# Between the mixer and the feed-forward of a two-layer backbone: an activation buffer released behind the pooled half, low parts first, and a weight product moved ahead

## The chip, the cores and the metric

One Trainium2 chip, one core of it. The metric is device time in microseconds (us). The kernel before took 1907.08 us, the median of 3 runs from 1905.47 to 1907.67.

## The reference

Two layers over 256 latent tokens (`h_lat`) and 256 context tokens (`h_ctx`) of width 1024, in fp32. Layer 0 is a convolution and pooling mixer followed by a dense SwiGLU (width 2816), layer 1 is neighbourhood attention followed by top-2-of-8 experts. Cut to what the change touches:

```python
def adaln(cond, w, b):                       # w_mod: (1024, 6 * 1024) per layer
    m = jax.nn.silu(cond) @ w + b
    return m.reshape(m.shape[:-1] + (N_MOD, D_MODEL))

def conv_pool_mixer(h, w_in, conv_w, pool_w, pool_scale, w_out):
    u = h @ w_in
    gate_b, gate_c, val, pin = jnp.split(u, [D_CONV, 2 * D_CONV, 3 * D_CONV], axis=-1)
    y_conv = gate_b * short_conv(gate_c * val, conv_w)
    y_pool = multiscale_pool(pin, pool_w, pool_scale)
    return jnp.concatenate([y_conv, y_pool], axis=-1) @ w_out

h = h + m[:, 2] * conv_pool_mixer(modulate(rmsnorm(h, g_mix), m[:, 0], m[:, 1]), ...)
f = modulate(rmsnorm(h, g_ffn), m[:, 3], m[:, 4])
h = h + m[:, 5] * swiglu(f, w_gate, w_up, w_down)
```

## The kernel before, in words

Every fp32 product is split: an operand becomes a high part (`ACT.Copy` to a reduced fp32 form, on ScalarE, ACT) and a low part (raw minus high, on VectorE, DVE), and `three` (L1657 to L1661) issues three matmuls on TensorE (PE), high by high, low by high, high by low. Weights stream from HBM through two raw slots (`raw_gu`, 2 MB each, and `raw_d`, 1 MB each) on the queue of SyncE (SP), in the fixed order `RAW`. Each engine runs a program written out by hand; semaphores order them.

The names used below:

- **Units.** `w0(n)` is the n-th weight unit in `raw_gu`: 0 to 3 the mixer's input weights, 4 and 5 its output weights, 6 onwards the feed-forward's gate and up columns of step g = n - 6. `d0(g)` is the down weights of step g. There are 22 steps, 0 to 10 for the context tokens (stream 0), 11 to 21 for the latent ones (stream 1).
- **Modulation.** `mod_rows_of(q, bank)` (L1646) multiplies the conditioning columns by one 2 MB unit q of `w_mod`, in two halves: its first half (behind the wait on `gu_land00` in the rows of the built program below) needs the unit's first 1 MB, its second half (behind `gu_land01`) the other; the trace counts 16 matmuls for it, the built program 8. Units 10 to 23 are spread over the feed-forward steps (`MOD_AT`); unit 10 belongs to step 0. It stands in slot 0 of `raw_gu`.
- **Output product.** `out_rows(s, tt, nh, dst)` is one 128-token tile tt of stream s by half nh of the output weights: 8 blocks `kt` of three matmuls, the pooled blocks 4 to 7 first, then the convolution blocks 0 to 3. Pooled activations are `yp_hi`, `yp_lo`, which are the memory of `a_hi`, `a_lo`; the convolution's are in `hi_d`, `lo_d`.
- **Norms.** `norm(k)` (L1669) transposes the normed rows on PE, `norm_mod(k, ...)` (L983) applies scale and shift on DVE, `norm_hi(k)` (L623) writes `a_hi` on ACT, `norm_lo(k, ...)` (L998) writes `a_lo` on DVE. k = 2 is the context stream before the feed-forward, k = 3 the latent one.
- **Residuals.** `residual_tile(tt, s, ...)` (L1030, L1032) adds a tile to `h_all` and counts `res`.
- **Steps.** `up0(g, part)` is 24 matmuls of step g for token tile `part`, into bank `part` of `pg`; `f_h` counts DVE's products of gate and up (L1188), whose inputs come from ACT's SiLU (L706). After `up0(g + 1, 0)` PE transposes step g's hidden tile (L1838), does its unit of modulation, `up0(g + 1, 1)`, and then the 24 matmuls of the down product, which need the low part of the hidden tile (L1208).

At the end of the mixer PE issues `out_rows(1, 0, 1, ...)`, `out_rows(1, 1, 1, ...)`, `up0(0, 0)` and `up0(0, 1)`. `norm_hi(2)` on ACT waits for the whole of `out_rows(1, 1, 1)` (`gu_used`), since it overwrites the pooled activations. On DVE stand in a row: `norm_mod(2)`, `residual_tile(0, 1)`, `lo_down(d0(0))`, `norm_lo(2)`, `residual_tile(1, 1)`, `lo(w0(7))`, the statistics and rows of norm 3. SP's order there is: feed-forward step 1's columns, then

```python
                elif g == 1:
                    sp.wait_ge(res, C + 4)
```

then step 1's down weights (L393), then unit 10 of `w_mod` (L379), step 2's columns (L386), step 2's down weights, unit 11 of `w_mod`. The `res` count of that wait is `residual_tile(1, 1)`; all that stands behind it in the queue is issued after it.

Of the kernel before, what the change touches and what calls it, by code (L numbers as in the profile page):

```python
# [46 lines left out]
C = 3  # L47
# [3 lines left out]
SET_OF = {q: n for n, set_ in enumerate(MOD_SETS) for q in set_}  # L51
# [6 lines left out]
W_FFN = 6  # L58
# [3 lines left out]
MOD_AT = {g: 10 + g if g < 10 else 9 + g for g in range(15) if g != 10}  # L62
# [34 lines left out]
def w0(n):  # L97

    return Unit(n, RAW_W[n] % 2, RAW_W[n] // 2 + 1) if n < GU_L1 else gu1(n - GU_L1)
# [18 lines left out]
def d0(g):  # L118
    return Down(g, g % 2, g // 2 + 1)
# [5 lines left out]
def backbone(nc, x, c, ctx_in, c_ctx, w_mod, b_mod, g_mix, g_ffn, g_final, w_in, conv_w, pool_w,  # L125
# [3 lines left out]
    with stack:  # L129
# [8 lines left out]
        def sem(name, owner=None):  # L138
            s = stack.enter_context(nc.semaphore(name))
            if owner:  # L140
                owned[owner].append(s)
            return s
# [112 lines left out]
        ptr, pm = turn_mix[:, 0, :], turn_mix[:, 1, :]  # L255
# [21 lines left out]
        u_mm = sem("u_mm", "pe"); u_ev = sem("u_ev", "dve")  # L277
        m_diff = sem("m_diff", "dve"); m_pool = sem("m_pool", "pe"); yp_set = sem("yp_set", "dve"); yc_set = sem("yc_set", "dve")
        yp_h = sem("yp_h", "act"); yp_l = sem("yp_l", "dve"); yc_h = sem("yc_h", "act"); yc_l = sem("yc_l", "dve")
        yc_done = sem("yc_done", "pe")  # L280
        g_dg = sem("g_dg", "dve"); g_mm = sem("g_mm", "pe"); g_ev = sem("g_ev", "act")
        res = sem("res", "dve"); y_tile = sem("y_tile", "pe")
        f_sil = sem("f_sil", "act"); f_h = sem("f_h", "dve")
# [292 lines left out]
        def _(act):  # L576
# [116 lines left out]
            stream_stats(2, 0, 1)  # L693
            hi(w0(6))
            hi_down(d0(0))
            act.wait_ge(gu_used, C + W_FFN)
            norm_hi(2)
            hi(w0(7))
            stream_stats(3, 1, 2)
# [113 lines left out]
            for q in range(2, 4):  # L813
                act.wait_ge(n_tr, C + 4 * NORM_FFN + q + 1)
                for kk in range(2):
                    kt = 2 * q + kk
# [93 lines left out]
            for n in range(4):  # L910
                nh, tt = n // 2, n % 2
# [12 lines left out]
        def _(dve):  # L924
# [29 lines left out]
            def lo_down(u):  # L954
                dve.wait_ge(d_hi, u.n + (C + 1))
                dve.tensor_tensor(lo_d[:, u.slot, :, :], raw_d[:, u.slot, :, :], hi_d[:, u.slot, :, :].bitcast(F32),  # L956
                                  ALU.subtract).then_inc(d_lo, 1)
# [38 lines left out]
            def norm_lo(k, q, hi_, lo_):  # L996
                dve.wait_ge(n_hi, k * 4 + (C + q + 1))
                dve.tensor_tensor(lo_, aT[:, 2 * q:2 * q + 2, :], hi_.bitcast(F32), ALU.subtract).then_inc(n_lo, 1)  # L998
# [171 lines left out]
                norm_mod(2, q, 0, 1, 0, turned_mix[q])  # L1170
            dve.wait_ge(y_tile, C + 2)
            residual_tile(0, 1, pair_of(pg, 0), grows[1])
            lo_down(d0(0))
            for q in range(4):
                k = slice(2 * q, 2 * q + 2)
                norm_lo(2, q, a_hi[:, k, :], a_lo[:, k, :])
            dve.wait_ge(gu_used, C + W_FFN)
            residual_tile(1, 1, pair_of(py, 0), grows[1])
            lo(w0(7))
# [412 lines left out]
            for n in range(4):  # L1592
                nh, tt = n // 2, n % 2
# [33 lines left out]
        def _(pe):  # L1627
# [8 lines left out]
            def mod_rows_of(q, bank):  # L1636

                slot, uses = RAW_M[q] % 2, RAW_M[q] // 2 + 1
                set_ = MOD_SETS[SET_OF[q]]
                u = set_.index(q)  # L1640
                a = LEAD - NS * u
                for kt in range(KD):
                    if kt % 4 == 0:
                        pe.wait_ge(gu_land[slot][kt // 4], uses * 32)
                    j = kt % 4
                    mm = pe.matmul(bank[32 * j:32 * j + 32, :], silp[:, a + 32 * kt:a + 32 * kt + 32], raw_gu[:, slot, kt, :],  # L1646
                                   start=kt < 4 and u == 0, stop=kt >= 4 and u == len(set_) - 1)
                mm.then_inc(mod_mm, 1)
# [8 lines left out]
            def three(dst, a, b, first, last):  # L1657

                pe.matmul(dst, a[0], b[0], start=first, stop=False)  # L1659
                pe.matmul(dst, a[1], b[0], start=False, stop=False)  # L1660
                return pe.matmul(dst, a[0], b[1], start=False, stop=last)  # L1661
# [17 lines left out]
            def wcols(u, kt, a, z):  # L1679
                return hi_gu[:, u.slot, kt, a:z], lo_gu[:, u.slot, kt, a:z]  # L1680
# [62 lines left out]
            for n in range(4):  # L1743
                pe.wait_ge(gu_lo, C + 2 * n + 2)
                for m in range(4):
# [5 lines left out]
                    for kt in range(KD):  # L1751
                        wait_a(None if e else 1, kt)
                        mm = three(pg[:, m % 2, :], wcols(w0(n), kt, m * P, m * P + P), (a_mix_hi[:, kt, :], a_mix_lo[:, kt, :]),
                                   kt == 0, kt == KD - 1)
# [3 lines left out]
                    if e == 7:  # L1758
# [3 lines left out]
                        for g in range(4):  # L1762
                            mm = pe.matmul(py[:, g, :], poolw[:, g, :], pin[:, g, :], start=True, stop=True)
# [9 lines left out]
            def out_rows(s, tt, nh, dst):  # L1773
                pe.wait_ge(gu_lo, C + 2 * (4 + nh) + 2)
                row = s * T + tt * P
                for n, kt in enumerate((4, 5, 6, 7, 0, 1, 2, 3)):
                    if kt >= 4:
                        pe.wait_ge(yp_l, C + kt - 3)
                        y_ = (yp_hi[:, kt - 4, row:row + P], yp_lo[:, kt - 4, row:row + P])
                    else:  # L1780
                        pe.wait_ge(yc_l, C + kt + 1)
                        y_ = (yc_hi[:, kt, row:row + P], yc_lo[:, kt, row:row + P])
                    mm = three(dst, y_, wcols(w0(4 + nh), kt, 0, UC), n == 0, n == KD - 1)
                return mm

            out_rows(0, 0, 0, py[:, 0, :])
# [28 lines left out]
            for g in range(FF0):  # L1815
                if 16 <= g < 20:
                    pe.wait_ge(ada_ev, C + len(MOD_SETS))
                    pe.wait_ge(n_xn, C + 10)
                    if g > 16:
                        pe.wait_ge(n_a, C + g)  # L1820
                    for kk in range(2):
                        for tt in range(TT):
                            kt = 2 * (g - 16) + kk
                            mm = pe.transpose(pm[:, kk * T + tt * P:kk * T + tt * P + P], xn[:, tt, kt * P:kt * P + P], ident[:, :])
                    mm.then_inc(n_tr, 1)
                if g + 1 < FF0:
                    up0(g + 1, 0)
                if g == 0:
                    pe.wait_ge(res, C + 4)
                    norm(3)  # L1830
                pe.wait_ge(f_h, C + g + 1)
                if g:
                    pe.wait_ge(f_lo, C + g)
                if g == STEPS0:
                    pe.wait_ge(g_ev, C + 3)
                for f in range(2):
                    for t in range(TT):
                        mm = pe.transpose(ptr[:, (f * TT + t) * P:(f * TT + t) * P + P], hnat[:, t, f * P:f * P + P], ident[:, :])  # L1838
                mm.then_inc(f_tr, 1)
                if g in MOD_AT:  # L1840
                    q = MOD_AT[g]
                    pe.wait_ge(ada_ev, C + SET_OF[q])
                    if q == 10:
                        pe.wait_ge(n_a, C + 12)
                    mod_rows_of(q, pm)
                if g + 1 < FF0:
                    up0(g + 1, 1)
                if g in MOD_AT and MOD_AT[g] == MOD_SETS[SET_OF[MOD_AT[g]]][-1]:
                    mod_fold(SET_OF[MOD_AT[g]], mod_rows_ffn, pm)
                pe.wait_ge(f_lo, C + g + 1)  # L1850
                if g % STEPS0 == STEPS0 - 1:
                    if g < STEPS0:
                        pe.wait_ge(ada_ev, C + 9)
                    else:
                        pe.wait_ge(n_a, C + 20)
                    gate_rows(2 + g // STEPS0)
                pe.wait_ge(d_lo, C + g + 1)
                if g == 0:
                    pe.wait_ge(n_a, C + 16)
                if g == STEPS0:  # L1860
                    pe.wait_ge(res, C + 6)
                for t in range(TT):
                    for nh in range(2):
                        for f in range(2):
                            mm = three(py[:, 2 * t + nh, :], (hT_hi[:, f, t * P:t * P + P], hT_lo[:, f, t * P:t * P + P]),
                                       (hi_d[:, g % 2, f, nh * 512:nh * 512 + 512], lo_d[:, g % 2, f, nh * 512:nh * 512 + 512]),
                                       g % STEPS0 == 0 and f == 0, g % STEPS0 == STEPS0 - 1 and f == 1)
                    if t == 0 and g % STEPS0 == STEPS0 - 1:
                        mm.then_inc(y_tile, 1)
                mm.then_inc(d_used, 1)  # L1870
# [72 lines left out]
            for kt in range(KD):  # L1943
# [3 lines left out]
                mm = pe.matmul(ptr[g32:g32 + 32, 0:T], wr[:, kt, :], aT[:, kt, :], start=kt < 4, stop=kt >= 4)  # L1947
            mm.then_inc(r_lt, 1)
            pe.wait_ge(r_lc, C + 1)
            for tt in range(TT):  # L1950
                mm = pe.matmul(pm[:, tt * NE:tt * NE + NE], hnat[:, 0, tt * P:tt * P + P], foldE[:, :], start=True, stop=True)
# [4 lines left out]
            for dst, terms in ((32, ((tri, 0),)), (40, ((ones, 0), (tri, 1))), (48, ((ones, 0), (ones, 1)))):  # L1956
                for n, (m_, tt) in enumerate(terms):
                    mm = pe.matmul(pm[:, dst:dst + NE], m_, route[:, tt, :], start=n == 0, stop=n == len(terms) - 1)
# [194 lines left out]
            for n in range(4):  # L2153
                nh, tt = n // 2, n % 2
                bank = (py[:, 0, :], py[:, 1, :], pg[:, 0, :], pg[:, 1, :])[n]
                if nh == 0:
                    pe.wait_ge(j_ylo, final + (C + 1))
                    pe.matmul(bank, back[:, tt, :], y_hi[:, 0:512], start=True, stop=False)
                    mm = pe.matmul(bank, back[:, tt, :], y_lo[:, 0:512], start=False, stop=True)
# [27 lines left out]
```

## Time and profile before

| | |
|---|---|
| median of 3 runs | 1907.08 us (1905.47 to 1907.67) |
| profiled execution, its own time | 1907.58 us |
| its span in the trace | 1905.7 us |
| PE busy | 1841.8 us, 97% of the span |
| DVE, ACT busy | 1329.8 us, 1038.2 us |
| mean HBM rate | 274 GB/s |

The time of an execution is its span and some 1.9 us around it. Busy time of PE is that of pipelined matmuls whose ends are modelled, so the gaps between them and the chain of work that ended last say more than the share. The places of this text are given in us from the start of the span: the mixer ends near 208, the steps of the feed-forward run from there to about 640.

### The profile page before, as it was taken

How to read it: one execution, taken by the hardware profiler on the slowest of the kernel's cores; microseconds unless marked ns; L12 is line 12 of the kernel's file. 1: busy time of each engine (PE TensorE's matmuls, PEld its weight loads, DVE VectorE, ACT ScalarE, POOL GpSimd, SP SyncE). 2: the span in 40 equal slices, each digit the busy share in tenths (PEclk: the TensorE clock that was granted, in tenths of full speed). 3: DMA queues.
4: the chain of work that ended last, by engine and by line, in shares of the span. 5: the costliest groups of instructions: out<-in, count | busy, mean ns of one | idle time of the engine just before them, and what ended most of it. 6: DMA issues, size and time to landing. Idle time of an engine off the chain costs nothing.

```text
span 1905.7 us, 26019 instructions
## 1 busy us (share of the span) xinstructions
PE 1841.8 (97%) x9713; PEld 1482.0 (78%) x9713; DVE 1329.8 (70%) x1263; ACT 1038.2 (54%) x886; POOL 49.2 (3%) x48
## 2 busy tenths in 40 slices
PE   5999999999999999979999999999999999999997
PEld 2678777777788897768877777888888888888886
DVE  4454644355555445668876668889899899888996
ACT  3232424333434345547665547667677676776764
POOL 0000021000000001200000000000000000000000
PEclk8899999999999999989999999999999999999999
DMA  9653498876854354258967779999999899999993
GB/s 325 243 190 110 144 331 300 298 269 228 281 176 154 133 178 132 56 211 316 379 224 266 271 249 354 376 335 381 356 351 371 320 387 357 343 375 339 372 351 147
DMA packets 271962, 523.19 MB, mean 275 GB/s; under 512 B 32258, under 2 KB 78016, under 8 KB 271872
## 3 DMA queue, kind: packets, MB, share of 16 engines
q1 hardware_dynamic: 270656, 517.91, 76.2%
q0 software_dynamic: 1216, 4.02, 0.5%
q8 instruction: 64, 1.05, 0.2%
q14 instruction: 26, 0.21, 0.0%
HBM read 516.83 MB, written 5.04 MB: 274 GB/s over the span
## 4 chain that ended last, share of the span: by engine, by line
PE 90%; DVE 4%; DMA 2%; issue 1%; ACT 1%; SPq 1%; DVEq 1%; POOL 0%; ACTq 0%
PE pg L1659 18%; PE pg L1661 18%; PE pg L1660 18%; PE py L1659 8%; PE py L1660 8%; PE py L1661 8%; PE turn_mix L1646 2%; PE py L1966 2%; PE turn_mix L2029 1%; PE turn_mix L1990 1%; DVE lo_gu L948 1%; DVE scr L983 1%; PE py L2004 1%; DMA raw_gu<-in_w_mod_dram 1%; PE turn_mix L1713 1%
## 5 line engine op out<-in xcount | busy, mean ns | idle before, releaser
L948 DVE TENSOR_TENSOR lo_gu<-raw_gu,hi_gu 128x2048 fp32r<-128x2048 f32 x302 | 681.0, 2289 | 221.3 <-ACT hi_gu L584 220.7
L584 ACT ACTIVATE hi_gu<-raw_gu 128x2048 fp32r<-128x2048 f32 x302 | 564.6, 1908 | 149.2 <-DMA raw_gu<-in_w_ff_up_dram 70.7
L1659 PE MATMUL pg<-hi_gu,a_hi 128*128 128x512 f32 x1256 | 503.8, 401 | 8.7 <-issue 3.8
L1661 PE MATMUL pg<-lo_gu,a_hi 128*128 128x512 f32 x1256 | 491.4, 391 | 0.0
L1660 PE MATMUL pg<-hi_gu,a_lo 128*128 128x512 f32 x1256 | 490.9, 391 | 0.0
L956 DVE TENSOR_TENSOR lo_d<-raw_d,hi_d 128x2048 fp32r<-128x2048 f32 x132 | 301.6, 2285 | 85.2 <-ACT hi_d L599 85.2
L599 ACT ACTIVATE hi_d<-raw_d 128x2048 fp32r<-128x2048 f32 x132 | 252.3, 1912 | 174.8 <-PE py L1661 107.7
L1659 PEld LDWEIGHTS pg<-hi_gu,a_hi 128*128 128x128 f32 x1256 | 236.7, 188 | 74.7 <-issue 25.7
L1661 PEld LDWEIGHTS pg<-lo_gu,a_hi 128*128 128x128 f32 x1256 | 236.3, 188 | 51.5
L1660 PEld LDWEIGHTS pg<-hi_gu,a_lo 128*128 128x128 f32 x1256 | 237.1, 189 | 46.5 <-issue 0.5
L1659 PE MATMUL py<-hi_d,hT 128*128 128x512 f32 x616 | 242.0, 393 | 0.2 <-DVE hT L1208 0.2
L1661 PE MATMUL py<-lo_d,hT 128*128 128x512 f32 x616 | 239.8, 389 | 0.0
L1660 PE MATMUL py<-hi_d,hT 128*128 128x512 f32 x616 | 239.7, 389 | 0.0
L1659 PEld LDWEIGHTS py<-hi_d,hT 128*128 128x128 f32 x616 | 115.7, 188 | 24.8 <-issue 0.8
L1661 PEld LDWEIGHTS py<-lo_d,hT 128*128 128x128 f32 x616 | 115.6, 188 | 24.3
L1660 PEld LDWEIGHTS py<-hi_d,hT 128*128 128x128 f32 x616 | 115.7, 188 | 24.0 <-issue 0.5
L874 ACT ACTIVATE hidden<-pg 128x512 f32<-128x512 f32 x56 | 33.5, 598 | 107.8 <-PE pg L1661 107.8
L1659 PE MATMUL pg<-hi_d,hi_gu 128*128 128x512 f32 x128 | 52.5, 410 | 12.7 <-DVE lo_d L998 12.7
L706 ACT ACTIVATE hidden<-pg 128x256 f32<-128x256 f32 x44 | 14.5, 381 | 80.6 <-PE pg L1661 80.6
L1659 PE MATMUL pg<-a_hi,hi_gu 128*128 128x256 f32 x192 | 54.4, 283 | 1.6 <-DVE a_lo L1023 1.6
L1660 PE MATMUL pg<-a_hi,lo_gu 128*128 128x256 f32 x192 | 54.3, 283 | 0.0
L1661 PE MATMUL pg<-a_lo,hi_gu 128*128 128x256 f32 x192 | 54.3, 283 | 0.0
(327 smaller groups left out, 1744.1 us busy)
## 6 DMA issues: line engine op xcount, KB each, us to landing
raw_gu<-in_we_gate_dram SPq DMA_DIRECT2D x224, 512.0 KB, 5.4
raw_gu<-in_we_up_dram SPq DMA_DIRECT2D x224, 512.0 KB, 6.4
raw_d<-in_we_down_dram SPq DMA_DIRECT2D x112, 1024.0 KB, 6.7
raw_gu<-in_w_mod_dram SPq DMA_DIRECT2D x96, 512.0 KB, 5.7
raw_gu<-in_w_ff_gate_dram SPq DMA_DIRECT2D x44, 512.0 KB, 7.6
raw_gu<-in_w_ff_up_dram SPq DMA_DIRECT2D x44, 512.0 KB, 8.4
raw_d<-in_w_ff_down_dram SPq DMA_DIRECT2D x22, 1024.0 KB, 10.3
raw_gu<-in_w_qkv_dram SPq DMA_DIRECT2D x40, 512.0 KB, 4.6
```

The costliest lines, as they stand in the source:

```text
L584: act.activation(dst[:, 4 * h:4 * h + 4, :], raw_gu[:, u.raw_slot, 4 * h:4 * h + 4, :], ACT.Copy).then_inc(gu_hi, 1)
L599: act.activation(hi_d[:, u.slot, :, :], raw_d[:, u.slot, :, :], ACT.Copy).then_inc(d_hi, 1)
L874: act.activation(hid, pg[:, 0, :], ACT.Silu).then_inc(f_sil, 1)
L948: dve.tensor_tensor(lo_[:, k, :], raw_gu[:, u.raw_slot, k, :], hi_[:, k, :].bitcast(F32), ALU.subtract).then_inc(gu_lo, 1)
L956: dve.tensor_tensor(lo_d[:, u.slot, :, :], raw_d[:, u.slot, :, :], hi_d[:, u.slot, :, :].bitcast(F32), ALU.subtract).then_inc(d_lo, 1)
L983: return dve.tensor_scalar(dst, src, gs, sh, ALU.mult, ALU.add)
L1646: mm = pe.matmul(bank[32 * j:32 * j + 32, :], silp[:, a + 32 * kt:a + 32 * kt + 32], raw_gu[:, slot, kt, :], start=kt < 4 and u == 0, stop ...
L1659: pe.matmul(dst, a[0], b[0], start=first, stop=False)
L1660: pe.matmul(dst, a[1], b[0], start=False, stop=False)
L1661: return pe.matmul(dst, a[0], b[1], start=False, stop=last)
L1713: mm = pe.matmul(turn_mix[:, kt // 4, (kt % 4) * P:(kt % 4) * P + P], gcol[:, kt:kt + 1].to_broadcast([P, P]), ident[:, :], start=True, st ...
L1966: mm = pe.matmul(bank[:, (kt % 4) * P:(kt % 4) * P + P], xn[:, tt, kt * P:kt * P + P], pick[:, tt, :], start=tt == 0, stop=tt == TT - 1)
```

## The change

It has three parts. (1) A new semaphore `yp_used` counts when PE has read the last pooled block (`kt == 7`, the fourth of eight) of `out_rows(1, 1, 1)`, and `norm_hi(2)` waits for it in place of the end of that product. (2) On DVE `norm_lo(2)` stands ahead of `lo_down(d0(0))`. (3) On PE `mod_rows_of(10, pm)` stands ahead of `up0(1, 0)` at step 0, where it stood behind the transposes of step 0's hidden tile.

```diff
-        yc_done = sem("yc_done", "pe")
+        yc_done = sem("yc_done", "pe"); yp_used = sem("yp_used", "pe")
...
             hi_down(d0(0))
-            act.wait_ge(gu_used, C + W_FFN)
+            act.wait_ge(yp_used, C + 1)
             norm_hi(2)
...
             residual_tile(0, 1, pair_of(pg, 0), grows[1])
-            lo_down(d0(0))
             for q in range(4):
                 k = slice(2 * q, 2 * q + 2)
                 norm_lo(2, q, a_hi[:, k, :], a_lo[:, k, :])
+            lo_down(d0(0))
...
                     mm = three(dst, y_, wcols(w0(4 + nh), kt, 0, UC), n == 0, n == KD - 1)
+                    if (s, tt, nh, kt) == (1, 1, 1, 7):
+                        mm.then_inc(yp_used, 1)
...
+                if g == 0:
+                    pe.wait_ge(ada_ev, C + SET_OF[MOD_AT[0]])
+                    pe.wait_ge(n_a, C + 12)
+                    mod_rows_of(MOD_AT[0], pm)
                 if g + 1 < FF0:
                     up0(g + 1, 0)
...
-                if g in MOD_AT:
+                if g and g in MOD_AT:
                     q = MOD_AT[g]
                     pe.wait_ge(ada_ev, C + SET_OF[q])
-                    if q == 10:
-                        pe.wait_ge(n_a, C + 12)
                     mod_rows_of(q, pm)
```

On PE, at the start of the step loop, between `up0(0, 1)` and `up0(1, 0)` (whose first matmul is the row with `gu_lo,f_h`):

```order
 L1660 MATMUL pg<-hi_gu,a_lo 128x512
 L1661 MATMUL pg<-lo_gu,a_hi 128x512
+L1646 MATMUL turn_mix<-raw_gu,late 32x512 [waits gu_land00,n_a,ada_ev]
+L1646 MATMUL turn_mix<-raw_gu,late 32x512 x3
+L1646 MATMUL turn_mix<-raw_gu,late 32x512 [waits gu_land01]
+L1646 MATMUL turn_mix<-raw_gu,late 32x512 x3
 L1659 MATMUL pg<-hi_gu,a_hi 128x512 [waits gu_lo,f_h]
 L1660 MATMUL pg<-hi_gu,a_lo 128x512
```

Unit 10's product, with its two waits for a landing, now stands in front of step 1's first half.

On PE, after the transposes of norm 3 and of step 0's hidden tile (L1838 before is L1844 after), ahead of `up0(1, 1)`:

```order
 L1669 MATMUL py<-ident,scr 128x128 x7
-L1838 MATMUL turn_mix<-ident,hidden 128x128 [waits f_h]
-L1838 MATMUL turn_mix<-ident,hidden 128x128 x3
-L1646 MATMUL turn_mix<-raw_gu,late 32x512 [waits gu_land00,n_a,ada_ev]
-L1646 MATMUL turn_mix<-raw_gu,late 32x512 x3
-L1646 MATMUL turn_mix<-raw_gu,late 32x512 [waits gu_land01]
-L1646 MATMUL turn_mix<-raw_gu,late 32x512 x3
+L1844 MATMUL turn_mix<-ident,hidden 128x128 [waits f_h]
+L1844 MATMUL turn_mix<-ident,hidden 128x128 x3
 L1659 MATMUL pg<-hi_gu,a_hi 128x512 [waits f_h]
```

The product is gone from there; the rest keeps its order.

On DVE, between the two residual tiles of stream 1:

```order
 L1030 TENSOR_TENSOR scr<-pg,raw_d 128x1024 [waits y_tile]
 L1032 TENSOR_TENSOR h_all<-h_all,scr 128x1024
-L956 TENSOR_TENSOR lo_d<-raw_d,hi_d 128x2048 [waits d_hi]
 L998 TENSOR_TENSOR a_lo<-scr,a_hi 128x512 [waits n_hi] x4
+L956 TENSOR_TENSOR lo_d<-raw_d,hi_d 128x2048 [waits d_hi]
 L1030 TENSOR_TENSOR scr<-py,raw_d 128x1024 [waits gu_used]
 L1032 TENSOR_TENSOR h_all<-h_all,scr 128x1024
```

The low part of the down weights changed places with the four low parts of the activations; both stand ahead of the second residual tile as before. ACT keeps its order, with the new semaphore in one wait, and SP's and POOL's queues are the same.

## Rows read from the trace of the kernel before

**Rows 1.** The page: PE's busy time; shares of the chain that ended last.

```profile
PE 1841.8 (97%) x9713; PEld 1482.0 (78%) x9713; DVE 1329.8 (70%) x1263; ACT 1038.2 (54%) x886; POOL 49.2 (3%) x48
PE 90%; DVE 4%; DMA 2%; issue 1%; ACT 1%; SPq 1%; DVEq 1%; POOL 0%; ACTq 0%
```

**Rows 2.** Busy time by stretch; PEclk is the granted share of 2.4 GHz.

```profile
core 0: us, PE busy (x) PEld busy (x) DVE busy (x) ACT busy (x) POOL busy (x), PEclk, DMA share, GB/s
208.30:211.20 2.90, 0.04 (x1) 0.07 (x1) 2.90 (x3) 2.89 (x5) 0.00 (x0) 0.93 0.00 0
211.20:214.20 3.00, 3.00 (x7) 2.41 (x8) 2.92 (x5) 3.00 (x3) 0.00 (x0) 0.50 0.00 0
```

**Rows 3.** PE in order of time: start, duration, idle before with its releaser.

```profile
205.17 0.39 PE L1661 MATMUL py<-lo_gu,a_hi 128*128 128x512 f32 x1
207.89 0.39 PE L1661 MATMUL py<-lo_gu,hi_d 128*128 128x512 f32 x1
211.16 0.77 PE L1659 MATMUL pg<-hi_gu,a_hi 128*128 128x512 f32 x1 [2.88 <-DVE a_lo L998]
223.37 0.39 PE L1661 MATMUL pg<-lo_gu,a_hi 128*128 128x512 f32 x1
225.30 0.50 PE L1659 MATMUL pg<-hi_gu,a_hi 128*128 128x512 f32 x1 [1.54 <-DVE hidden L1188]
```

**Rows 4.** DVE in order of time, 208.1 to 222.7.

```profile
208.13 2.28 DVE L956 TENSOR_TENSOR lo_d<-raw_d,hi_d 128x2048 fp32r<-128x2048 f32 x1
210.33 2.49 DVE L998 TENSOR_TENSOR a_lo<-scr,a_hi 128x512 fp32r<-128x512 f32 x4
...
214.03 1.23 DVE L1032 TENSOR_TENSOR h_all<-h_all,scr 128x1024 f32<-128x1024 f32 x1
...
221.20 1.42 DVE L1006 TENSOR_SCALAR scr<-h_all,st 128x1024 f32<-128x1024 f32 x2
```

**Rows 5.** ACT in order of time: `norm_hi(2)`.

```profile
208.31 2.19 ACT L623 ACTIVATE a_hi<-scr 128x512 fp32r<-128x512 f32 x4 [7.07 <-PE py L1661]
```

**Rows 6.** SP's queue in order of time: its DMA issues.

```profile
215.28 0.37 SPq L393 DMA_DIRECT2D raw_d<-in_w_ff_down_dram  x1
215.69 2.30 SPq L379 DMA_DIRECT2D raw_gu<-in_w_mod_dram  x4
```

**Rows 7.** DMA of 216.0 to 225.8; unit 10's second and fourth issue (216.2, 217.46), us to landing.

```profile
DMA packets 1699, 3.49 MB, mean 356 GB/s; under 512 B 80, under 2 KB 419, under 8 KB 1699
...
raw_gu<-in_w_mod_dram SPq DMA_DIRECT2D x1, 512.0 KB, 6.9
...
raw_gu<-in_w_mod_dram SPq DMA_DIRECT2D x1, 512.0 KB, 8.3
```

**Rows 8.** PE in order of time, 230.9 to 241.

```profile
230.92 1.91 PE L1669 MATMUL py<-ident,scr 128*128 128x128 f32 x16
...
233.19 1.92 PE L1646 MATMUL turn_mix<-raw_gu,late 128*32 128x512 f32 x16
...
240.98 0.50 PE L1659 MATMUL py<-hi_d,hT 128*128 128x512 f32 x1 [0.19 <-DVE hT L1208]
```

**Rows 9.** DVE in order of time: norm 3 to the low part of `hT`.

```profile
232.21 3.71 DVE L983 TENSOR_SCALAR scr<-py,gsT,modT 128x256 f32<-128x256 f32 x8 [6.97 <-PE py L1669]
...
240.24 0.69 DVE L1208 TENSOR_TENSOR hT<-turn_mix,hT 128x512 fp32r<-128x512 f32 x1
```

**Rows 10.** PE busy by stretch, the steps after step 0.

```profile
225.30:640.00 414.70, 412.33 (x2049) 326.10 (x2050) 203.27 (x178) 161.20 (x153) 22.09 (x22) 1.00 0.72 248
```

**Rows 11.** Two other idle stretches of PE, and the granted clock behind each.

```profile
842.59 1.24 PE L1958 MATMUL turn_mix<-poolw,late 128*128 128x8 f32 x5 [2.38 <-DVEq L1363]
842.60:845.60 3.00, 2.29 (x10) 2.19 (x10) 1.54 (x9) 1.23 (x1) 0.00 (x0) 0.50 1.05 419
853.33 0.47 PE L1659 MATMUL pg<-hi_gu,a_hi 128*128 128x512 f32 x1 [2.11 <-issue]
853.40:856.40 3.00, 3.00 (x14) 2.44 (x14) 2.90 (x3) 1.19 (x1) 0.00 (x0) 1.00 0.00 0
```

## The prediction, made before the changed kernel ran

> **What bounds the kernel now.** I read the page first. PE is busy for 1841.8 us and carries 90% of the chain that ended last [rows 1]: whatever delays PE delays the end, and whatever fills one of its few gaps gains at most that gap. So I went to the gaps around the change, by PE in order of time [rows 3]. There are two. The first lies between the mixer's last matmul, which starts at 207.89 and ends 0.39 later at 208.28, and `up0(0, 0)` at 211.16: 2.88 us, ended by DVE's `norm_lo(2)`. The stretches [rows 2] add what that row does not say: behind the gap PE was granted half of its clock (1.2 of 2.4 GHz) for the 3.0 us from 211.2 to 214.2, in which 7 matmuls ran. At full clock those 3.0 us of work take 1.5, so the gap costs another 1.5 us. The second gap is the 1.54 us before `up0(1, 0)` at 225.30, ended by the product of gate and up.
>
> Then the engines that end these gaps. DVE had no pause from 208.13 to the second residual tile, which ends at 214.03 + 1.23 = 215.26 [rows 4]. ACT's `norm_hi(2)` began at 208.31, as the mixer's last product ended [rows 5]. Last SP's queue [rows 6]: its first issue after the mixer is at 215.28, 0.02 us after that residual tile, and unit 10 of `w_mod` is issued behind it, in four pieces from 215.69. From 225.30 to 640 PE is busy for 412.33 of 414.70 us [rows 10], so in the steps that follow nothing can take up a delay. What PE's start of step 0's down product, at 240.98 [rows 8], gains or loses is what the kernel gains or loses.
>
> **Part 1, the earlier release.** The last pooled block of `out_rows(1, 1, 1)` is 12 matmuls from its end; the 12th before last starts at 205.17 and ends at 205.56 [rows 3]. `norm_hi(2)` then takes its 2.19 us from about 205.6 to 207.8 instead of 208.31 to 210.50 [rows 5]. This alone moves nothing: DVE reaches `norm_lo(2)` only at 210.33, behind the low part of the down weights.
>
> **Part 2, the swapped low parts.** With `a_hi` complete by 207.8, `norm_lo(2)` can start where that low part stood, at 208.13 instead of 210.33. The first of its four pieces (2.49 / 4 = 0.62 us) ends at 208.75; before, it ended at 210.95 and PE began at 211.16, 0.21 us later. PE begins at 208.96: 2.2 us are gained, and the gap shrinks to 0.7 us. The later pieces come every 0.62 us, while PE takes six matmuls to use one. A gap of 1.54 us left the clock alone (24 matmuls from 225.30 to 230.92, 0.23 us each, [rows 3, 8]), so the 1.5 us at half clock go too. PE ends `up0(0, 1)` at 223.76 - 3.7 = 220.1. The displaced low part of the down weights is needed at 240.98 and costs nothing. And `residual_tile(1, 1)` does not move: 2.28 and 2.49 us stand ahead of it in either order, so it still ends at 215.26.
>
> **Part 3, unit 10 ahead of `up0(1, 0)`.** The idea fits PE's second gap: 1.85 us of work [rows 8] into a wait. But its data are tied to that residual tile through SP's queue. The order there is 1 MB of down weights at 215.28, then unit 10. Its second piece, issued at 216.2, landed 6.9 us later, at 223.1, and completes the first half; its fourth, issued at 217.46, landed 8.3 us later, at 225.8 [rows 7]. From 216.0 to 225.8 the queue moved 3.49 MB at 356 GB/s, about all of this load, so it is transfer and not latency. Before, PE needed unit 10 at 233.19 [rows 8], 7.4 us after it had landed. After, PE is there at 220.1 and stands until 223.1, does half of the product (0.93 us), stands again until 225.8, does the rest, and starts `up0(1, 0)` at 225.8 + 0.93 = 226.7 instead of 225.30. **The move costs 1.4 us, with the 3.7 us gained before it already inside.** Queued behind it on PE are `up0(1, 0)` and norm 3, for which DVE waits. The product of gate and up is no longer in the way: DVE ends norm 3's rows at 222.6 [rows 4] and needs 0.76 us more.
>
> **What it gives back later: nothing.** The place that unit 10 leaves, 233.19 to 235.05, looks like a gain of 1.85 us. But the down product waits for DVE, whose chain runs from norm 3: transposes at 230.92 [rows 8], DVE's norm at 232.21, the low part of `hT` at 240.24 [rows 9], PE at 240.98 with 0.19 us of idling. The chain is 240.98 - 230.92 = 10.06 us, whatever PE does meanwhile. The 1.85 us become idling: 0.19 + 1.85 = 2.0 us ahead of the down product.
>
> **The clock.** PE will stand for 5.7 us between 220.1 and 225.8 with 0.93 us of work in it. A gap of 2.88 us was enough for half clock [rows 2, 3], so I expect such a stretch behind 225.8. The trace has no pair of gaps like this one, so its price is bounded: 0 below, and above, as one stretch like that at 211.2, 1.5 us. I take 1.5, since the standing is longer than in that row. It delays norm 3, so it counts in full. The 2.0 us gap ahead of the down product is less sure: behind 2.38 us the clock was halved, behind 2.11 us and 1.54 us it was full [rows 3, 11]. Its price is 0 or 1.5 us; the rows split evenly, and I take 0.8.
>
> **The sum**: 1.4 (landing) + 1.5 (first stretch) + 0.8 (second) = +3.7 us. On the profiled execution's own 1907.58 us that is 1911.3; that execution lies 0.5 us above the median of 1907.08, so by the median it is 1910.8. I say 1911.0. A measurement of this kernel tells some 0.2% from no change, which is 3.8 us: the forecast lies just at that bound.
>
> **Rivals.**
>
> *The rows come in time, and it is not slower.* If unit 10 had landed before 221.3, PE would do it inside its wait and start `up0(1, 0)` about 0.2 us behind the product of gate and up, at 222.6 + 0.76 + 0.2 = 223.6, 1.7 us earlier than 225.30: 1907.1 - 1.7 = 1905.4. The point from which it decides is a landing of the second half at 225.30 - 0.93 = 224.4; before that the change gains, after it it loses. Against it: SP's issue hangs on 215.26, and nothing in the change moves that or the 3 MB. What could help is a faster transfer than 356 GB/s. The Trainium skill ("DMA: Bandwidth & Descriptors", the section on bandwidth) gives 425 GB/s for 16 MB transfers; at that rate, an estimate from that page, the 3.1 MB would take 7.4 instead of 8.8 us, landing at 224.4, and the sum would lose its first term. The row's 356 GB/s is this very transfer, and the sum goes by it. Chance 0.06.
>
> *The gate binds but the clock stays.* Only the landing counts: +1.4, 1908.5. For it: 0.93 us of work break the standing. Against it: each row with 2.38 us or more of idling fell. Chance 0.1.
>
> *The delay is absorbed later.* Unit 11's issue waits for unit 10's product, so its transfer leaves SP some 7 us earlier and makes room in the queue for the steps behind it. For a gain PE would have to wait for a landing there, and in 414.7 us it idles 2.4 [rows 10]. Result 1907.1. Chance 0.05.
>
> *Both clock stretches in full.* The stretch at 211.2 began inside the gap: a mean of 0.93 over the 2.9 us before it [rows 2] is some 0.4 us at half clock, in which PE did nothing. Had PE been at work for all of the 3.4 us, they would have cost 1.7. Twice that: +1.4 + 1.7 + 1.7 = +4.8, 1911.9; this is the upper half of the forecast.
>
> **How the numbers follow.** The forecast (gate, and half clock behind it) has 0.79. Within it the second stretch is there (1911.5 to 1912.5, slower by over 0.2%) or not (1909.8 to 1910.8, within 0.2%), about evenly. The range reaches from the rival without clock loss, 1908.3, to 1913.0. Slower by over 0.2%: 0.45, the half of the forecast with both stretches and a little more. Within: 0.51, the other half with all three rivals. Faster by over 0.2%, 1903.3 or less, has no mechanism; the best case is 1905.4; 0.04 is left for what I have not seen.
>
> **What the profile of the changed kernel would show.** Part 1: `norm_hi(2)` starts at 205.6. Part 2: `norm_lo(2)` from 208.1, PE's gap before `up0(0, 0)` 0.7 us and full clock from 211 to 214. Part 3: SP's issue still at 215.3; PE idle ahead of L1646 by some 3 us, released by the DMA of `w_mod`, and again by 1.8 us in the middle of it; `up0(1, 0)` at 226.7 or later; half clock in the 3 us behind 225.8; norm 3 at 232.4 to 234; the down product about 10.1 us after it, with 2 us of idling; from there all of the trace later by the same amount. The prediction is wrong if SP's issue comes earlier than 215.3, if PE does not wait at L1646, or if the down product starts less than 10 us after norm 3.

## The result and the profile after

| | before | changed |
|---|---|---|
| median of 14 runs | 1906.94 us (1903.22 to 1909.18) | 1910.28 us (1908.73 to 1916.9) |
| profiled execution, its own time | 1907.58 us | 1911.25 us |
| its span | 1905.7 us | 1908.9 us |

The ratio is 1.0019, with a 95% interval of 1.0012 to 1.0027: 3.6 us slower, between 2.3 and 5.1 (the two medians lie 3.3 us apart). The forecast was 1911.0 us in a range of 1908.3 to 1913.0.

The chain that ended last names the mechanism by itself. These are its pieces from the mixer's end on in the changed kernel (start, us, what), with PE's and DVE's many small pieces left out:

```profile
213.48 1.24 DVE h_all L1032
...
214.73 0.37 SPq L393
215.14 0.47 SPq L379
...
216.83 8.39 DMA raw_gu<-in_w_mod_dram
...
225.26 1.93 PE turn_mix L1646 x8
...
235.58 3.56 DVE scr L983 x8
...
243.69 0.61 DVE hT L1208
```

It runs from the second residual tile through SP's queue and an 8.39 us transfer into the second half of unit 10's product, and from norm 3 over DVE to the down product. In the kernel before, the chain there was PE's work and DVE's with one 0.39 us piece of ACT's, without SP or a transfer.

The starts of PE (start, duration, idle before and its releaser) answer to [rows 3, 8]:

```profile
208.41 0.47 PE L1659 MATMUL pg<-hi_gu,a_hi 128*128 128x512 f32 x1 [0.67 <-DVE a_lo L998]
222.63 1.06 PE L1646 MATMUL turn_mix<-raw_gu,late 128*32 128x512 f32 x8 [3.07 <-DMA raw_gu<-in_w_mod_dram]
225.26 1.93 PE L1646 MATMUL turn_mix<-raw_gu,late 128*32 128x512 f32 x8 [1.56 <-DMA raw_gu<-in_w_mod_dram]
234.28 1.91 PE L1669 MATMUL py<-ident,scr 128*128 128x128 f32 x16
...
244.34 0.79 PE L1659 MATMUL py<-hi_d,hT 128*128 128x512 f32 x1 [2.22 <-DVE hT L1208]
```

All of this execution runs 0.54 us ahead of the one before already at the mixer's end (207.74 against 208.28), so I count from there. The feed-forward starts 0.67 us behind it instead of 2.88. Then PE stands 3.07 us ahead of unit 10's product and 1.56 us in the middle of it. Norm 3 comes at 26.5 us instead of 22.6, the down product at 36.6 instead of 32.7.

The granted clock (PEclk, the share of 2.4 GHz) by stretch, to set beside [rows 2]:

```profile
core 0: us, PE busy (x) PEld busy (x) DVE busy (x) ACT busy (x) POOL busy (x), PEclk, DMA share, GB/s
208.40:211.40 3.00, 3.00 (x13) 2.49 (x14) 3.00 (x4) 3.00 (x2) 0.00 (x0) 1.00 0.00 0
...
223.70:225.20 1.50, 0.00 (x0) 0.00 (x0) 0.00 (x0) 0.00 (x0) 0.00 (x0) 0.50 1.06 365
225.30:230.40 5.10, 5.10 (x16) 2.76 (x17) 0.00 (x0) 2.15 (x2) 0.00 (x0) 0.50 1.12 355
230.50:234.20 3.70, 3.70 (x17) 3.02 (x17) 0.00 (x0) 1.46 (x1) 0.00 (x0) 1.00 1.03 398
244.40:247.40 3.00, 3.00 (x7) 2.42 (x8) 3.00 (x3) 0.67 (x1) 0.72 (x2) 0.50 0.96 280
247.60:640.00 392.40, 390.22 (x1919) 308.32 (x1918) 191.99 (x164) 152.67 (x145) 13.95 (x17) 1.00 0.71 245
745.00:755.00 10.00, 7.31 (x41) 5.33 (x41) 4.32 (x11) 5.19 (x9) 4.75 (x2) 1.00 0.29 60
```

Half clock is gone behind the first gap. It came back inside the second wait for unit 10, where PE still stood, and held to 230.4: 1.5 us of it cost nothing, the next 5.1 us slowed work. It came again for at least 3.0 us behind the gap ahead of the down product. From 247.6 to 640 PE idles 2.2 us, as before [rows 10]: nothing is given back there.

ACT, DVE and SP, for [rows 4 to 6]:

```profile
205.05 2.20 ACT L623 ACTIVATE a_hi<-scr 128x512 fp32r<-128x512 f32 x4 [4.36 <-PE py L1661]
```

```profile
207.57 2.49 DVE L998 TENSOR_TENSOR a_lo<-scr,a_hi 128x512 fp32r<-128x512 f32 x4
209.98 2.28 DVE L956 TENSOR_TENSOR lo_d<-raw_d,hi_d 128x2048 fp32r<-128x2048 f32 x1
...
213.48 1.23 DVE L1032 TENSOR_TENSOR h_all<-h_all,scr 128x1024 f32<-128x1024 f32 x1
```

```profile
214.73 0.37 SPq L393 DMA_DIRECT2D raw_d<-in_w_ff_down_dram  x1
215.14 2.21 SPq L379 DMA_DIRECT2D raw_gu<-in_w_mod_dram  x4
...
227.25 1.91 SPq L379 DMA_DIRECT2D raw_gu<-in_w_mod_dram  x4
```

Counted from the mixer's end, the high parts start 2.7 us earlier (205.05 is 2.69 us ahead of it, 208.31 was 0.03 us behind), the low parts where the down weights' stood, and the second residual tile ends 7.0 us after the mixer's end, as before (215.26 - 208.28). SP issues 0.02 us later. Unit 11 is issued at 227.25 instead of 235.18, 7.4 us earlier counted from the mixer's end, and no gain from it shows in the steps that follow.

### The profile page after: what moved, and what is told of

Its sections match the earlier page's. It is cut to its first block, busy times and chain, and to the rows that moved or that the text cites. A ratio compares the mean times of both kernels' runs of the same rounds, so it can differ in the third digit from the quotient of the medians.

```text
span 1908.9 us, 26020 instructions
## 1 busy us (share of the span) xinstructions
PE 1842.3 (97%) x9713; PEld 1482.3 (78%) x9713; DVE 1330.1 (70%) x1263; ACT 1037.8 (54%) x886; POOL 47.0 (2%) x48
## 4 chain that ended last, share of the span: by engine, by line
PE 89%; DVE 4%; DMA 2%; issue 1%; SPq 1%; ACT 1%; DVEq 1%; POOL 0%; ACTq 0%
PE pg L1659 18%; PE pg L1661 17%; PE pg L1660 17%; PE py L1659 8%; PE py L1660 8%; PE py L1661 8%; PE turn_mix L1646 2%; PE py L1970 2%; PE turn_mix L2033 1%; PE turn_mix L1994 1%; DMA raw_gu<-in_w_mod_dram 1%; DVE lo_gu L948 1%; DVE scr L983 1%; PE py L2008 1%; SPq L425 1%
```

## The experiments

A total of this kernel scatters: the medians of before, measured three more times, were 1906.97, 1907.26 and 1907.42 us, with single runs from 1901.8 to 1912.8. The stretches at half clock are part of it. In the attention and expert layers, which no edit touches, they fall differently: from 745 to 755 us the mean clock was 0.83 in the profile of before and 1.00 in the changed one (above), which for 10 us is 10 x 0.17 = 1.7 us. So each experiment is read in two ways: by its ratio with the 95% bounds, and by the time from the end of the mixer's last matmul to the start of step 0's down product, called the **crossing** here: 32.7 us before, 36.6 after. A crossing comes from one profiled execution, with whatever stretches of half clock fell in it. That matters most for before: its gap of 2.88 us stands in two of the experiments too, with full clock behind it, so 1.5 us of the 32.7 are not there in every execution.

| kernel | crossing, us | against before | ratio to before (95%) |
|---|---|---|---|
| before | 32.7 | | |
| changed | 36.6 | +3.9 | 1.0019 (1.0012 to 1.0027) |
| changed, profiled again | 36.4 | +3.7 | |
| parts 1 and 2 | 32.3 | -0.4 | 1.0008 (1.0000 to 1.0017) |
| part 2 alone | 33.1 | +0.4 | 1.0009 (0.9997 to 1.0021) |
| part 3 alone | 34.1 | +1.4 | 1.0003 (0.9994 to 1.0012) |
| changed, wait filled | 34.1 | +1.4 | 1.0016 (1.0005 to 1.0027) |
| before, unit 10 issued first | 31.2 | -1.5 | 0.9996 (0.9983 to 1.0009) |
| changed, unit 10 issued first | 30.7 | -2.0 | 0.9988 (0.9977 to 0.9998) |
| changed, unit 10 issued first, DVE's chain split | 28.3 | -4.4 | 0.9975 (0.9966 to 0.9984) |
| changed, unit 10 issued first, norm 3 ahead | 27.0 | -5.7 | **0.9965 (0.9954 to 0.9976)** |
| unit 10 issued first, norm 3 ahead, product unmoved | 29.0 | -3.7 | 0.9987 (0.9978 to 0.9996) |
| parts 1 and 2, norm 3 ahead | 29.4 | -3.3 | 0.9981 (0.9971 to 0.9991) |

### Parts 1 and 2 alone

```diff
-                if g == 0:
-                    pe.wait_ge(ada_ev, C + SET_OF[MOD_AT[0]])
-                    pe.wait_ge(n_a, C + 12)
-                    mod_rows_of(MOD_AT[0], pm)
...
-                if g and g in MOD_AT:
+                if g in MOD_AT:
```

> The changed kernel with unit 10's product back behind the transposes (parts 1 and 2 alone). Theory (the landing of unit 10 and the clock behind the wait for it cost the time): PE starts the feed-forward 2.2 us and ends its first step's columns 3.6 us earlier than before, then waits for the product of gate and up, so that norm 3 starts 1.7 us earlier and the down product of step 0 as well; where the 3.5 us wait halves the clock, up to 1.7 us of that are lost again. Total 0 to 1.7 us below before. Rival (the release and the swap themselves do the harm): as slow as the changed kernel, about 3 us above before.

PE in order of time, with the first matmuls of the feed-forward and of step 1, norm 3, and the down product:

```profile
210.15 0.47 PE L1659 MATMUL pg<-hi_gu,a_hi 128*128 128x512 f32 x1 [0.67 <-DVE a_lo L998]
...
224.53 0.50 PE L1659 MATMUL pg<-hi_gu,a_hi 128*128 128x512 f32 x1 [3.22 <-DVE hidden L1188]
...
231.69 1.91 PE L1669 MATMUL py<-ident,scr 128*128 128x128 f32 x16
...
241.75 0.50 PE L1659 MATMUL py<-hi_d,hT 128*128 128x512 f32 x1 [0.19 <-DVE hT L1208]
```

Without part 3 the crossing is below before's, which refutes the rival that the release and the swap did the harm. But it is only 0.4 us below. Of the 3.7 us gained ahead of it, 1.7 went into a longer wait for the product of gate and up (3.22 us instead of 1.54). Another 1.5 went with the clock, which was granted at half from 225.3 to 228.7: step 1's 24 matmuls took 231.69 - 224.53 = 7.16 us instead of the 5.62 of [rows 3, 8]. The total says no gain, or up to 0.17% of loss; I expected 0 to 1.7 us of gain, and the total missed that. The crossing doesn't explain a loss; what the rest of the total is stays open within the scatter.

### Part 2 alone

The same kernel with the wait of `norm_hi(2)` as it was:

```diff
-            act.wait_ge(yp_used, C + 1)
+            act.wait_ge(gu_used, C + W_FFN)
```

> The kernel before with the two low parts swapped on DVE and nothing else (part 2 alone). Theory: the high parts come as before, the first at 0.6 us after the mixer's end, so PE starts the feed-forward about 1.4 us after it, 1.5 us earlier than before and 0.7 us later than with the release as well; the end of the gap no longer halves the clock. Total 0 to 1.5 us below before. Rival (the release is what moves the start): start 2.9 us after the mixer's end as before.

```profile
210.39 0.47 PE L1659 MATMUL pg<-hi_gu,a_hi 128*128 128x512 f32 x1 [1.54 <-DVE a_lo L998]
```

The first gap was 1.54 us: the swap is worth 1.3 of the 2.2 us, the release the other 0.9 (expected 1.5 and 0.7). The rival, that the release alone moves the start, is out. It too ended in a longer wait at step 1 (3.25 us) with half clock behind it, crossing 33.1, 0.4 above before. The total is not told from before, and the gain of 0 to 1.5 us that I expected does not show.

### Part 3 alone

The kernel before with the third part of the change only.

> The kernel before with unit 10's product moved alone (part 3, without the earlier start). Theory: the first half of the product runs at once behind the first step's columns at 223.8, the second waits for the landing at 225.8, so PE idles about 1 us there, the clock stays, norm 3 starts at about 232.3 and the down product 10.1 us later: 1.4 us above before, or up to 3.1 where the 2 us gap ahead of the down product halves the clock. Rival (the move is free, only its combination with the earlier start hurts): norm 3 no later than before, total within 0.5 us of before.

```profile
209.78 0.47 PE L1659 MATMUL pg<-hi_gu,a_hi 128*128 128x512 f32 x1 [2.89 <-DVE a_lo L998]
...
221.69 1.07 PE L1646 MATMUL turn_mix<-raw_gu,late 128*32 128x512 f32 x8 [0.79 <-DMA raw_gu<-in_w_mod_dram]
224.33 1.06 PE L1646 MATMUL turn_mix<-raw_gu,late 128*32 128x512 f32 x8 [1.57 <-DMA raw_gu<-in_w_mod_dram]
...
241.00 0.50 PE L1659 MATMUL py<-hi_d,hT 128*128 128x512 f32 x1 [2.24 <-DVE hT L1208]
```

The mixer ended at 206.89 here, and the second half of unit 10's product began 17.4 us later; in the changed kernel it was 17.5. The landing does not care when PE comes. The crossing is 1.4 us above before, the forecast's first term to the tenth, and the 2.24 us gap ahead of the down product is there. In this execution the 2.89 us gap at the start left the clock full, where a gap of 2.88 us halved it in the kernel before [rows 2, 3]. PE came 1.5 us earlier to unit 10 for it, and that too was only a longer wait. So the agreement to the tenth is in part luck: the 1.4 is counted from an execution of before with half clock behind its first gap. Counted from one with full clock there (crossing 31.2, below) the landing costs 2.9 us. The total is not told from before; it fits +1.4 as well as 0.

### The wait filled

Spare matmuls, whose result nobody reads, in the changed kernel's two waits:

```diff
+            def keep_busy(count):
+                for _ in range(count):
+                    pe.matmul(py[:, 0, :], a_hi[:, 0, 0:P], hi_gu[:, 1, 0, :], start=True, stop=True)
...
                 for kt in range(KD):
+                    if q == 10 and kt == 4:
+                        keep_busy(6)
...
                     pe.wait_ge(n_a, C + 12)
+                    pe.wait_ge(res, C + 4)
+                    pe.wait_ge(gu_lo, C + 2 * (W_FFN + 1) + 2)
+                    keep_busy(12)
                     mod_rows_of(MOD_AT[0], pm)
```

> The changed kernel with 12 spare matmuls in PE's wait ahead of unit 10's product and 6 in the middle of it, whose result nobody reads; they end before the two landings. Theory (part of the loss is the clock behind the standing): the landings and the waits' ends stay, the clock is full behind 225.8, norm 3 starts at about 232.4 instead of 234.8 counted from the same mixer end, total 2 to 3 us below the changed kernel and 1.4 to 3 us above before. Rival (the clock has no part, all is the landing and the chain behind it): total as the changed kernel, within 0.5 us.

The clock, and PE in order of time:

```profile
226.00:231.00 5.00, 5.00 (x26) 3.46 (x27) 0.00 (x0) 2.09 (x2) 0.00 (x0) 1.00 1.11 353
```

```profile
223.20 1.06 PE L1652 MATMUL turn_mix<-raw_gu,late 128*32 128x512 f32 x8 [0.16 <-DMA raw_gu<-in_w_mod_dram]
225.92 1.06 PE L1652 MATMUL turn_mix<-raw_gu,late 128*32 128x512 f32 x8
232.50 1.91 PE L1675 MATMUL py<-ident,scr 128*128 128x128 f32 x16
...
242.55 0.50 PE L1665 MATMUL py<-hi_d,hT 128*128 128x512 f32 x1 [2.24 <-DVE hT L1208]
```

From the second half's start to norm 3 it takes 232.50 - 225.92 = 6.58 us; in the changed kernel 234.28 - 225.26 = 9.02. The same product half and 24 matmuls in both, 2.4 us apart: this is the price of the clock behind the wait, paid back by 18 matmuls that compute nothing. The crossing, 34.1, is that of part 3 alone. The evidence is one execution at full clock with the wait filled, against two at half clock without. In the total I expected 2 to 3 us below the changed kernel; the medians differ by 1.4 and the bounds of the two ratios overlap, so the total alone shows nothing here.

### Unit 10 issued first

In SP's queue, step 1's down weights (with their wait for the residual tile) behind unit 10 instead of ahead of it:

```diff
                 elif g == 1:
-                    sp.wait_ge(res, C + 4)
+                    return
...
                     load_raw(r, wm[n // 12][n % 12])
+                    if n == 10:
+                        sp.wait_ge(res, C + 4)
+                        sp.dma_start(raw_d[:, 1, :, :], dw[1]).then_inc(d_land[1], 16)
```

> The changed kernel with unit 10 of w_mod issued ahead of step 1's down weights, so that SP does not hold it behind the second residual tile. Theory: unit 10 lands before 212, PE does its product inside the wait for gate and up without idling ahead of it, step 1's first half starts at 223.6 (1.7 us before the place in the kernel before), the down product at about 239.3 with 2 us of idling ahead of it; total 0 to 1.7 us below before, some 4 us below the changed kernel. Rival (the harm is the order on PE, whatever the landing): total as the changed kernel.

```profile
219.94 1.92 PE L1649 MATMUL turn_mix<-raw_gu,late 128*32 128x512 f32 x16
223.22 0.50 PE L1662 MATMUL pg<-hi_gu,a_hi 128*128 128x512 f32 x1 [1.36 <-DVE hidden L1191]
228.80 1.91 PE L1672 MATMUL py<-ident,scr 128*128 128x128 f32 x16
...
238.86 0.50 PE L1662 MATMUL py<-hi_d,hT 128*128 128x512 f32 x1 [2.22 <-DVE hT L1211]
```

Unit 10's 16 matmuls run at once, with no wait ahead of them or in the middle, and 1.36 us are left of the wait for gate and up. Same order on PE, other landing: 5.9 us less than in the changed kernel, ratio 0.9988 against 1.0019, bounds apart. This decides against the rival that the order on PE is the harm. And 238.86 - 228.80 = 10.06 us: DVE's chain behind norm 3 is untouched. Against parts 1 and 2 alone the moved product does not start step 1 any earlier: it starts 15.05 us after the mixer's end in both. What is gained there, 7.16 - 5.58 = 1.6 us, is the clock, which stayed full with work in the wait.

The control, the same edit to the kernel before:

> The kernel before with unit 10 of w_mod issued ahead of step 1's down weights and nothing else. Theory: in the kernel before PE reads unit 10 some 7 us after its landing, so an earlier landing changes nothing: down product 32.7 us after the mixer's end, or 1.4 less where the clock stays full behind the first gap; total within 1 us of before. Rival (the earlier transfer helps by itself, through the queue): total 2 us or more below before.

Ratio 0.9996, with 1 inside its bounds: where nobody waits for unit 10, no worth of an earlier landing shows. The crossing was 31.2; the 1.5 us below before are the first gap (2.87 us) without half clock behind it in this execution, as in part 3 alone.

### DVE's chain split, and norm 3 ahead

Both start from the kernel with unit 10 issued first. The one moves norm 3's scale and shift on DVE behind two low parts that don't need it:

```diff
-                if g == 0:
-                    for q in range(4):
-                        norm_mod(3, q, 0, 1, 1, py[:, q, :])
...
                 if g + 1 < FF0:
                     lo_down(d0(g + 1))
+                if g == 0:
+                    for q in range(4):
+                        norm_mod(3, q, 0, 1, 1, py[:, q, :])
```

> The kernel with unit 10 issued first, and on DVE at step 0 the low parts of step 2's first half and of step 1's down weights ahead of norm 3's scale and shift instead of behind them. Theory (DVE's chain behind norm 3 holds the down product and is why the place that unit 10 left gives nothing): the chain shortens by the two instructions of 2.28 us, PE's 2.2 us gap ahead of the down product closes, which then starts some 28.5 us after the mixer's end instead of 30.7 (32.7 in the kernel before); total 4 us below before. Rival (the down product waits for something else, such as ACT's high parts or a landing): start and gap as with unit 10 first alone.

The other moves norm 3's transposes on PE:

```diff
+                if g == 0:
+                    pe.wait_ge(res, C + 4)
+                    norm(3)
                 if g + 1 < FF0:
                     up0(g + 1, 0)
-                if g == 0:
-                    pe.wait_ge(res, C + 4)
-                    norm(3)
```

> The kernel with unit 10 issued first, and on PE norm 3's transposes ahead of step 1's first half instead of behind it. Theory: the transposes fill what is left of the wait for gate and up, DVE's chain begins 5.6 us earlier and no longer decides, and the down product starts 27 to 27.5 us after the mixer's end with no gap ahead of it; total 5 to 6 us below before. Rival (norm 3's rows come too late and the transposes only push the wait): start at 28.5 or later, total no lower than with the split chain.

PE in order of time, first of the split chain, then of norm 3 ahead:

```profile
231.54 1.91 PE L1672 MATMUL py<-ident,scr 128*128 128x128 f32 x16
...
239.22 0.39 PE L1662 MATMUL py<-hi_d,hT 128*128 128x512 f32 x1
```

```profile
208.93 0.47 PE L1662 MATMUL pg<-hi_gu,a_hi 128*128 128x512 f32 x1 [0.67 <-DVE a_lo L1001]
...
220.00 1.92 PE L1649 MATMUL turn_mix<-raw_gu,late 128*32 128x512 f32 x16
222.07 1.94 PE L1672 MATMUL py<-ident,scr 128*128 128x128 f32 x16
...
235.25 0.39 PE L1662 MATMUL py<-hi_d,hT 128*128 128x512 f32 x1
```

With the chain split, norm 3 to the down product is 7.68 us instead of 10.06, and the gap ahead of the down product is gone: it was DVE's order that made unit 10's old place worthless. The crossing is 28.3, 28.5 expected. With norm 3 ahead, PE is busy for 26.13 of the 26.9 us of the crossing, and the 0.67 us at its start are the only gap above 0.2 us. The crossing is 27.0, as expected. It is the fastest kernel here: 1900.55 us, 0.35% below before.

### What the move is worth once its data are early

The fastest kernel with unit 10's product back in its old place:

> As the kernel with unit 10 issued first and norm 3's transposes ahead, but with unit 10's product back behind the transposes of the hidden tile. Theory (with its data early, the moved product fills a wait and is worth what it fills): PE waits some 1.7 us for norm 3's rows instead of 0, and carries the 1.85 us later, so the down product starts 28.5 to 28.8 us after the mixer's end instead of 27.0; total 1.5 to 1.9 us above the kernel with both. Rival (the move never matters): start at 27.0, same total.

Crossing 29.0 against 27.0, total 1904.67 us (ratio 0.9987 against 0.9965, bounds just apart). So the moved product is worth 2.0 us by the crossing, about its own 1.85, where its data are there and DVE's chain does not decide. The totals differ by some 4 us where I expected 1.5 to 1.9; the crossing explains half of that, and the rest stays open. I expected 28.5 to 28.8 for the crossing, since I had the wait for norm 3's rows at 1.7 us and it was 1.98.

Parts 1 and 2 with norm 3 ahead, and SP's queue as it was:

> Parts 1 and 2 with norm 3's transposes ahead of step 1's first half, and neither the moved product nor the earlier issue of unit 10. Theory: unit 10, landed at 17.5 us after the mixer's end, is read at about 22 and holds nothing; start of the down product as in the kernel with the earlier issue, 28.5 to 28.8 us after the mixer's end, total 3.5 to 4.5 us below before. Rival (the earlier issue is needed here too, since step 2's first half lands late and DVE waits for it): the down product at 30 or later.

Crossing 29.4, total 1903.66 us, 3.6 us below before by its ratio of 0.9981. The expected total held; the crossing is 0.6 to 0.9 us above what I gave, with a 2.01 us wait for norm 3's rows instead of 1.7 and 0.17 us ahead of the down product. The earlier issue is not needed here: read behind the transposes, unit 10 has landed.

### The changed kernel again

> The changed kernel once more, for its clock. Theory (the gate is fixed, the clock's stretches fall differently from execution to execution): unit 10's second half again 17.5 us after the mixer's end, the first matmul of step 1 0.9 to 1.9 us behind it, norm 3 between 25.0 and 26.6 us after the mixer's end, the down product 10.06 us behind norm 3. Rival (the clock falls the same way each time): norm 3 at 26.55 as in the first profile.

One profiled execution, 1912.57 us. The mixer ended at 208.78; PE and the clock:

```profile
223.67 1.39 PE L1646 MATMUL turn_mix<-raw_gu,late 128*32 128x512 f32 x8 [3.04 <-DMA raw_gu<-in_w_mod_dram]
226.31 1.94 PE L1646 MATMUL turn_mix<-raw_gu,late 128*32 128x512 f32 x8 [1.26 <-DMA raw_gu<-in_w_mod_dram]
235.14 1.91 PE L1669 MATMUL py<-ident,scr 128*128 128x128 f32 x16
...
245.20 0.50 PE L1659 MATMUL py<-hi_d,hT 128*128 128x512 f32 x1 [2.25 <-DVE hT L1208]
```

```profile
226.30:231.10 4.80, 4.79 (x15) 2.54 (x16) 0.00 (x0) 1.79 (x1) 0.00 (x0) 0.50 1.10 348
245.30:248.30 3.00, 3.00 (x13) 2.45 (x14) 2.97 (x3) 0.37 (x1) 0.68 (x2) 1.00 1.02 311
```

The second half begins 17.5 us after the mixer's end again, norm 3 follows it 8.83 us later (9.02 in the first profile, 6.58 with the wait filled) and the down product norm 3 by 10.06. Norm 3 comes 26.4 us after the mixer's end, within the 25.0 to 26.6 that I gave but close to the rival's 26.55: the stretch behind unit 10 fell the same way both times. The one behind the later gap did not. Behind the 2.25 us gap ahead of the down product the clock stayed full this time, where 2.22 us halved it in the first profile.

## Why the prediction was right, and where it missed

- **Parts 1 and 2** came as forecast: the first gap 0.67 us (0.7 forecast), the clock full behind it, the second residual tile unmoved. That the gain would be swallowed was right as well, and more general than I had it. I laid it to unit 10 alone. Parts 1 and 2 by themselves put nearly all of it into the wait for gate and up and the clock behind.
- **Part 3, the landing.** Forecast +1.4 us and a landing 17.5 us after the mixer's end (225.8); the changed kernel's second half began 17.5 us after the mixer's end, so step 1 at full clock would start 17.5 + 0.93 = 18.4 against 17.0 before: +1.4, and part 3 alone measured +1.4. Both stand against the profiled execution of before, with half clock behind its first gap. I took that stretch for a fixed part of before, "the gap costs another 1.5 us", and in the two other profiles with that gap it was not there; against those the landing costs 2.9. The transfer went at its old rate, 358 GB/s from 215.5 to 225.3, which is also why the rival of a faster one failed; by the 425 GB/s of the Trainium skill ("DMA: Bandwidth & Descriptors", bandwidth), the first term would have vanished, and no run here shows that rate for this load.
- **Nothing given back.** The chain of 10.06 us behind norm 3 held in before, changed, part 3 alone and unit 10 first, and fell to 7.68 when it was split. The gap ahead of the down product was 2.2 us, forecast 2.0.
- **The clock behind the wait was mis-sized.** The sum took 1.5 us, from the one row at hand, a stretch behind one gap. It cost 2.4 us, shown by the filled wait. The step that failed is the bound: I wrote "above, as one stretch like that at 211.2". Behind two gaps in a row (3.07 and 1.56 us, with 1.06 us of work between) the clock stayed halved for at least 5.1 us, longer than any stretch that I had looked at near the change. A bound from above taken from a single event of a milder kind is none. For the same reason norm 3 came at 26.5 us, 234.8 on the scale of before, outside the 232.4 to 234 that I gave.
- **The second stretch** was taken at even chances, 0.8 us. It was there in one profile of the changed kernel and not in the other. But of the five profiles with a gap of 2.2 us ahead of the down product (changed twice, part 3 alone, wait filled, unit 10 first) only that one has it, so the even split of the rows was too dear; one in five would be 0.3 us.
- **The total agreed better than its terms.** By the first profile the terms are 1.4 + 2.4 + 1.5 = 5.3 us where I had 3.7; by the second 1.4 + 2.3 + 0 = 3.7. The first profile differs from that of before by 3.7 us in time, in part because the changed one started 0.5 us ahead and found full clock from 745 to 755 us where the other did not. The measured 3.6 us (2.3 to 5.1) is taken over many such draws; it does not confirm 3.7 term by term. The filled wait and the crossings measure the terms, and they say that a first term counted from a costly draw of before, a clock term too small and a second one too large together came out near the total: the close agreement is in part luck.
- **The chances.** The forecast and its three rivals, 0.79 + 0.1 + 0.06 + 0.05, make 1.00 already, and half of the forecast is 0.395. By that, slower would be 0.395 and within 0.605. The last count, 0.45, 0.51 and 0.04, does not follow from them.

## What to carry to other kernels

Before work is moved into a wait, look up when its operand lands and what the queue that loads it stands behind: here a load was held by the semaphore wait of the load ahead of it, which fills another buffer. Gains ahead of a fixed arrival are only more waiting, and on this engine waiting can cost more than its own length, because the clock can be halved behind it; the same product in the same place went from a loss to a gain of its own length once its transfer was issued first and DVE's chain no longer decided. And a place that is vacated is a gain only on the engine that decides: shorten the other engine's chain first.

## What the runs showed of the hardware that was not expected

The granted clock is not a function of the gap's length. Gaps of 2.88, 2.89 and 2.87 us at the same place of the program were followed by half clock in the kernel before and by full clock in two experiments, and gaps of 2.22 and 2.25 us ahead of the down product by half and by full clock. In the one execution with spare matmuls in the wait the clock stayed up: 18 of them saved 2.4 us of the crossing.
